# Triangular block inversion in an RWKV scan: the running inverse transposed by TensorE and ScalarE in place of VectorE

### Which function is being tuned?

```python
def wkv_scan(s0, r, w, k, v, kk, a, reverse):
    def step(S, inp):
        r_t, w_t, k_t, v_t, kk_t, a_t = inp
        sa = jnp.einsum('bhvk,bhk->bhv', S, -kk_t)
        S = S * w_t[:, :, None, :] + sa[..., None] * (kk_t * a_t)[:, :, None, :] + v_t[..., None] * k_t[:, :, None, :]
        return S, jnp.einsum('bhvk,bhk->bhv', S, r_t)
    xs = tuple(jnp.moveaxis(z, 1, 0) for z in (r, w, k, v, kk, a))
    s_fin, ys = lax.scan(step, s0.astype(jnp.float32), xs, reverse=reverse)
    return s_fin, jnp.moveaxis(ys, 0, 1)
```

### What does the change do?

In levels 1 to 4 the two VectorE transposes of X are taken out, with their semaphore. In their place stands what level 5 had already: TensorE multiplies X by the identity into a turn bank, after the work of `between(q, lv, 1)`, and ScalarE copies the bank into XTM. The second product of the next level waits for ScalarE's copy. ScalarE's extra copy into XO stays with level 5 alone.

```diff
--- before.py
+++ after.py
@@ -355,7 +355,6 @@
         fill_taken = sem("fill_taken")
         turn_ready = sem("turn_ready")
         turn_taken = sem("turn_taken")
-        x_turned = sem("x_turned")
         begun = sem("begun")
         state_ready = sem("state_ready")
         gn_ready = sem("gn_ready")
@@ -752,7 +751,7 @@
                     S, first = mats[q % 2], UNITS[q][0]
                     fa, la = half_of(first), half_of(1 - first)
                     pe.wait_ge(begun, q + 1)
-                    last_x = [None, None]
+                    last_x, t_at = [None, None], None
                     for lv in range(1, LEVELS - 1):
                         p_at = fills[0]
                         for hf in range(2):
@@ -767,8 +766,8 @@
                         last_x = [fills[0], fills[0] + 1]
                         for hf in range(2):
                             b = open_fill(p_at + hf)
-                            if lv > 1:
-                                pe.wait_ge(x_turned, 8 * q + 2 * (lv - 2) + hf + 1)
+                            if t_at is not None:
+                                pe.wait_ge(turn_taken, t_at + hf + 1)
                             for h4 in range(4):
                                 for i in range(2):
                                     kp = half_of(i)
@@ -776,17 +775,16 @@
                                                    start=True, stop=True)
                             mm.then_inc(fill_ready, 1)
                         between(q, lv, 1)
-                        if lv == LEVELS - 2:
-                            t_at = turns[0]
-                            for hf in range(2):
-                                b = open_turn()
-                                pe.wait_ge(fill_taken, last_x[hf] + 1)
-                                for h4 in range(4):
-                                    for i in range(2):
-                                        kp = half_of(i)
-                                        mm = pe.matmul(ps[kp, b, h4 * HD:(h4 + 1) * HD], S[XM][kp, hf, h4, :], ident[kp, kp],
-                                                       start=True, stop=True)
-                                mm.then_inc(turn_ready, 1)
+                        t_at = turns[0]
+                        for hf in range(2):
+                            b = open_turn()
+                            pe.wait_ge(fill_taken, last_x[hf] + 1)
+                            for h4 in range(4):
+                                for i in range(2):
+                                    kp = half_of(i)
+                                    mm = pe.matmul(ps[kp, b, h4 * HD:(h4 + 1) * HD], S[XM][kp, hf, h4, :], ident[kp, kp],
+                                                   start=True, stop=True)
+                            mm.then_inc(turn_ready, 1)
                         between(q, lv, 2)
                     lv, p_at = LEVELS - 1, fills[0]
                     for hf in range(2):
@@ -1367,14 +1365,14 @@
                     for lv in range(1, LEVELS):
                         between(q, lv, 0)
                         between(q, lv, 1)
-                        if lv == LEVELS - 2:
+                        if lv < LEVELS - 1:
                             for hf in range(2):
                                 xT = turned()[:, 0:256].rearrange("p (h m) -> p h m", h=4)
                                 la = slice(HD - HD * UNITS[q][0], P - HD * UNITS[q][0])
-                                act.activation(mats[q % 2][XO][la, hf], xT[la], ACT.Copy)
+                                if lv == LEVELS - 2:
+                                    act.activation(mats[q % 2][XO][la, hf], xT[la], ACT.Copy)
                                 act.activation(mats[q % 2][XTM][:, hf], xT, ACT.Copy)\
                                    .then_inc(turn_taken, 1)
-                        if lv < LEVELS - 1:
                             between(q, lv, 2)
 
             def last_norm():
@@ -1983,10 +1981,6 @@
                         between(q, lv, 0)
                         for hf in range(2):
                             tt(S[XM][:, hf], S[XM][:, hf], four_blocks(filled()), ALU.subtract).then_inc(fill_taken, 1)
-                        if lv < LEVELS - 2:
-                            for hf in range(2):
-                                dve.wait_ge(fill_taken, fills[0] - 1 + hf)
-                                dve.transpose(S[XTM][:, hf], S[XM][:, hf]).then_inc(x_turned, 1)
                         between(q, lv, 1)
                         between(q, lv, 2)
                     for hf in range(2):
```

### Where does the old version spend its time?

The page is one execution under the profiler, slowest core; times in us unless marked ns, Lnnn a source line. Parts: engine busy times, 40 slices in busy tenths (PEclk is TensorE's granted clock), DMA queues, the critical chain, the costliest instruction groups (busy, mean ns, idle before and its releaser), DMA issues.

```text
span 3214.1 us, 51582 instructions
## 1 busy us (share of the span) xinstructions
PE 3105.5 (97%) x20122; PEld 2717.6 (85%) x20122; DVE 2019.0 (63%) x4322; ACT 1139.6 (35%) x1544; POOL 11.2 (0%) x23
## 2 busy tenths in 40 slices
PE   7989989999999999999999979999999999999998
PEld 4966658999999998888887966999999998888887
DVE  2875645587878536656666564487878725665566
ACT  3611104354544532222223353345454532222222
POOL 0000000000000000000000000000000000000000
PEclk8999989999999999999999999999999999999999
DMA  6345514456565766666663303356565675666763
GB/s 227 111 155 191 198 33 138 133 190 206 181 213 182 256 196 214 202 232 215 212 235 123 118 14 138 117 176 220 170 227 174 227 246 180 224 222 208 237 206 132
DMA packets 280789, 584.95 MB, mean 182 GB/s; under 512 B 17616, under 2 KB 181584, under 8 KB 274208
## 3 DMA queue, kind: packets, MB, share of 16 engines
q1 hardware_dynamic: 139808, 424.38, 39.8%
q10 hardware_dynamic: 139008, 151.00, 14.2%
q0 software_dynamic: 1792, 7.01, 0.6%
HBM read 478.77 MB, written 103.55 MB: 181 GB/s over the span
## 4 chain that ended last, share of the span: by engine, by line
PE 89%; DVE 7%; DMA 2%; ACT 1%; issue 1%; SPq 0%; ACTq 0%; DVEq 0%
PE ps L1137 33%; PE ps L575 13%; PE ps L577 13%; PE ps L576 13%; PE ps L1113 4%; DVE arena L1546 3%; PE ps L653 3%; DMA ring<-in_ada 2%; PE ps L548 1%; PE ps L636 1%; DVE w_lo L1546 1%; PE ps L1086 1%; PE ps L775 1%; PE ps L763 1%; PE ps L722 1%
## 5 line engine op out<-in xcount | busy, mean ns | idle before, releaser
L1546 DVE TENSOR_TENSOR w_lo<-ring,w_hi 128x1024 fp32r<-128x1024 f32 x568 | 692.3, 1220 | 342.3 <-ACT w_hi L1206 341.5
L575 PE MATMUL ps<-hT_hi,w_hi 128*128 128x384 f32 x2576 | 872.6, 339 | 0.3 <-ACT arena L1474 0.3
L576 PE MATMUL ps<-hT_lo,w_hi 128*128 128x384 f32 x2576 | 860.8, 334 | 0.0
L577 PE MATMUL ps<-hT_hi,w_lo 128*128 128x384 f32 x2384 | 797.1, 334 | 0.0
L1206 ACT ACTIVATE w_hi<-ring 128x1024 fp32r<-128x1024 f32 x370 | 391.7, 1060 | 982.7 <-PE ps L577 783.1
L1137 PE MATMUL ps<-w_hi,ga_hi 128*128 128x512 f32 x1512 | 596.5, 395 | 0.0
L1137 PE MATMUL ps<-w_lo,ga_hi 128*128 128x512 f32 x1512 | 596.5, 395 | 0.0
L1137 PE MATMUL ps<-w_hi,ga_lo 128*128 128x512 f32 x1512 | 596.5, 395 | 0.0
L1546 DVE TENSOR_TENSOR arena<-arena 128x512 bf16<-128x512 bf16 (+7 forms) x943 | 429.3, 514 | 104.2 <-PE ps L1113 94.4
L575 PEld LDWEIGHTS ps<-hT_hi,w_hi 128*128 128x128 f32 x2576 | 483.5, 188 | 3.6 <-issue 3.1
L1494 ACT ACTIVATE w_hi<-ring 128x1024 fp32r<-128x1024 f32 x224 | 238.2, 1063 | 697.9 <-PE ps L1137 628.5
(11 more groups left out here) (301 smaller groups left out, 2189.5 us busy)
## 6 DMA issues: line engine op xcount, KB each, us to landing
ring<-in_u SPq DMA_DIRECT2D x256, 512.0 KB, 3.7
ring<-in_v SPq DMA_DIRECT2D x256, 512.0 KB, 3.3
ring<-in_ada SPq DMA_DIRECT2D x96, 512.0 KB, 4.8
act_dram<-arena SPq DMA_DIRECT2D x256, 192.0 KB, 3.9
g_dram<-arena ACTq DMA_DIRECT2D x48, 1024.0 KB, 4.2
arena<-g_dram ACTq DMA_DIRECT2D x32, 1536.0 KB, 9.5
arena<-act_dram ACTq DMA_DIRECT2D x32, 1536.0 KB, 15.2
ring<-in_mix_in SPq DMA_DIRECT2D x42, 512.0 KB, 3.3
```

The lines of the kernel that those rows point to most:

```text
L575: pe.matmul(out, hi[:, c, :], hT_hi[:, c, :], start=(c == 0), stop=False)
L576: pe.matmul(out, hi[:, c, :], hT_lo[:, c, :], start=False, stop=False)
L577: mm = pe.matmul(out, lo[:, c, :], hT_hi[:, c, :], start=False, stop=(c == DC - 1))
L1546: return dve.tensor_tensor(out, a, b, op)
```

### What were the times without the change?

| | |
|---|---|
| median of 3 runs | 3215.89 us (3209.43 to 3217.86) |
| profiled execution: time / span | 3215.89 us / 3214.1 us |
| PE busy | 3105.5 us (97%) |
| VectorE (DVE) busy | 2019.0 us (63%) |
| ScalarE (ACT) busy | 1139.6 us (35%) |
| mean HBM traffic | 181 GB/s |

### Faster or slower?

The edit cost 0.64% of the run time.

The changed kernel takes 3229.1 us (median of 6), the kernel before 3210.84 us (median of 6): 1.0064 times as long, 95% interval 1.0045 to 1.0084, so slower by 14 to 27 us.

The account below looks back on a forecast made before the run. TensorE was taken to bound most of the block inversion stage; 26 us of passes, less 3 returned and 6 absorbed, plus 1 of new waits, gave +18 us, about 3234 us; predicted 3233 us, range 3222 to 3246.

Parts of the forecast that it names:

- TensorE bounds the stage, VectorE's transposes are hidden, about 3 us come back: Block inversion, 181 to 430 us: of some 18 us of removed VectorE transposes, 3 us return, mainly in the first unit.
- The passes add 24 x 1.1 = 26 us: Block inversion, 24 levels: identity passes of about 1.1 us each stand in TensorE's order ahead of the next level's product.
- 5 to 6 us fall into waits that TensorE has anyway: Over the stage: passes partly fill TensorE's waits, 2.5 us on streamed tiles and 2.4 us in one output loop.
- New waits of 1 to 2 us, among them for ScalarE's copy: Last unit, first level, without filler ahead of the passes, or where ScalarE's short convolution work precedes its copy: 1 to 2 us.
- The sum, +18 us: Whole kernel: 26 - 3 - 6 + 1 = +18 us, so about 3234 us; slower given 0.81.
- The other side, no slower at about 3213 us: Passes fill TensorE's idle and hidden waits while VectorE's 18 us come off; within 0.3% given 0.14, faster 0.05.

### Why the prediction came out right in its sum, and where it was off

The stage is the block inversion of six scan units, from the first unit's first level product to the last unit's first solution product. The cause of the slowdown: levels 1 to 4 of the six units got 24 pairs of identity passes on TensorE, 26 us at 1.1 us a pair, in the order of the engine that bounds the stage, while the VectorE work that they replace had been hidden. Of the 26 us, 16 to 18 remained in the kernel's time; the rest fell mostly into waits that TensorE had anyway. Two runs take each side alone: without the transposes and without the passes the stage went from 263.3 to 260.2 us; with both, to 275.4; with the change it takes 274.0. With every pass of these levels done twice it took 291.6.

- *TensorE bounds the stage, VectorE's transposes are hidden, about 3 us come back.* The first two held; what came back was 1.5 to 3.2 us of 18. With the transposes taken out and nothing put in, the stage took 260.2 us, against 263.3 and 261.6 in two profiles of the kernel before, the middle four units 175.4 against 175.5 and 174.6, and the whole kernel 3211.98 us, as before. In the first unit, which lost 1.5 us, TensorE's longest wait for VectorE fell from 2.66 to 2.00 us; its granted clock over that unit was 1.00 instead of 0.96, which the prediction did not have.
- *The passes add 24 x 1.1 = 26 us.* Each pair measures 1.10 to 1.15 us in the trace. In the middle four units they are 17.6 us, and the units became 8.6 us longer.
- *5 to 6 us fall into waits that TensorE has anyway.* This term was mis-sized: over the middle four units alone it is 8 to 9 us. Of the output loops' waits the prediction counted one line, 2.4 us in the stage; a second line had 1.6 more, and all 4.0 are gone in the changed kernel. Of the tile stream's waits it counted the idle time between matmuls, 2.5 us. The waits also sat inside the matmul records on streamed tiles, where the profile calls TensorE busy; the prediction named such hidden waits where it argued the opposite outcome, and gave them nothing in its sum. In the middle units these 256 records took 42.1 us (40.6 in a second profile) before and 38.1 after, so 2.5 to 4.0 us less, and in two units of the kernel before they fell from 21.2 to 16.7 us when each load was cut to an eighth. With the loads cut, the change cost 6.9 us in these two units instead of 4.6 to 5.0. A row of the trace of before pointed there: TensorE's weight loads waited 12.3 us for tiles in the stage, and 5.6 after the change. The Trainium skill, "Perfetto Trace Analysis", section "Identifying the Most-Contended Engine", says that matmul busy time is no good measure of how near TensorE is to its limit, as pipelined instructions look smaller in a trace; this trace agrees on the measure, though here the records were too large: 4.5 of the 82.1 us busy in the two units were waits for tiles.
- *New waits of 1 to 2 us, among them for ScalarE's copy.* No such cost was found for ScalarE: with the passes added but the products fed by VectorE's transposes, the middle units took 184.35 us, against 184.13 with the change. Of the 9.4 us that TensorE waits ahead of the identity passes, 6.0 us stood before ahead of the next level's first product (4.8) and of level 5's own passes (1.2). The other 3.4 us are new, and the waits ahead of a level's second product fell from 4.9 to 2.9 us: 1.4 us net, the size forecast, for VectorE and not for ScalarE.
- *The sum, +18 us.* The medians moved by 18.3 us, from 3210.84 to 3229.1; against the kernel before as it ran beside the later experiments (3213.14 us) it is 16.0. The traces show less: the stage grew by 10.7 us in one pair of profiles, by 12.5 against a second profile of the kernel before. The profiled execution of the changed kernel was among its fastest, 3223.9 us, 5 us under its median, and only 8.0 us over the profiled one of the kernel before: the stretch ahead of the stage, where nothing was changed, happened to be 3.5 us shorter (173.67 against 177.20 us). Part of the gap is clock: unit 6, the last, took 43.97 us at 0.80 before and 45.19 at 0.89 after, but 40.81 at 0.88 in the kernel before with cut loads, which unit 6 does not use (DMA share 0.01 in both). So at like clock unit 6 cost 4.4 us by this pair, as much as its four pairs of passes, and 2.8 us by another (43.17 at 0.84 in the second profile of the kernel before, 45.95 at 0.85 in the changed kernel with cut loads). With that the stage's rise is 12 to 15 us (first unit 0.9, middle four 8.6 to 9.5, last 2.8 to 4.4). Where the rest lies, 1 to 6 us of the 16 to 18, was not traced. So the sum was met in part by luck: a waits term that was too small by several us, and a rest that the traces do not place.
- *The other side, no slower at about 3213 us.* That needed the waits to take in all 26 us. In the middle units they took about half. Doubling the passes cost another 11.1 us there, of 15.1 us of further records.

The Trainium skill, "VectorE: DVE Perf Modes", section "The three transpose paths", says that VectorE's transpose works in blocks of 32 x 32 only, and its "Rules for kernel authors" call it the fastest for such blocks. The trace agrees on the cost: 0.77 us a pair on VectorE, against 1.1 us on TensorE and then 0.85 us on ScalarE. The limit of 32 itself no run here shows; X's blocks in levels 1 to 4 hold at most 32 tokens. Besides the length of the work, the slack of its engine counts: from 186 to 402 us of the kernel before VectorE was busy 135 of 216 us, TensorE 205.

### What carries over to other kernels?

Before moving work between engines, ask which of them is waited for in that very stretch: here 0.77 us on an engine with slack was nearly free, and 1.1 us on the bounding engine cost about half of its length where other work surrounded it, and nearer two thirds (16 to 18 of 26 us) over the whole kernel, since only the rest was made up, mostly by waits that the engine had anyway. To size what the waits can take in, look inside the busy records too: compare the shortest time of a group of matmuls with its time where its operands arrive late, and read the waits of the weight loads beside those of the matmuls. And test both sides alone, taking the old work out and putting the new work in beside it; together they settle how much of a change's cost is what it added and how much it got back for what it removed.

### What had not been expected of the hardware

TensorE's clock fell after a wait in one kernel and not in the other. Early in the first unit of the kernel before, TensorE waits for VectorE; behind that wait its products run longer than the same products do later (start, us; idle before in brackets):

```profile
...
186.05 1.15 PE L775 MATMUL ps<-arena,hslab 64*64 64x64 f32 x32 [2.66 <-DVE arena L1546]
...
187.13 1.69 PE L722 MATMUL ps<-arena 64*128 64x128 f32 x16
...
202.69 1.16 PE L722 MATMUL ps<-arena 64*128 64x128 f32 x16
...
```

The windows of that stretch and of the 6 us behind it, before, then after:

```profile
...
177.20:186.00 8.80, 4.42 (x106) 3.15 (x104) 8.69 (x13) 2.44 (x5) 0.00 (x0) 1.00 0.18 56
186.00:192.00 6.00, 5.95 (x82) 3.90 (x84) 5.86 (x16) 2.43 (x5) 0.00 (x0) 0.72 0.23 95
...
```

```profile
...
173.67:182.00 8.33, 5.49 (x142) 4.24 (x142) 8.23 (x11) 3.16 (x7) 0.00 (x0) 1.00 0.03 6
182.00:188.00 6.00, 4.73 (x92) 3.42 (x90) 5.85 (x15) 3.01 (x7) 0.00 (x0) 1.00 0.46 171
...
```

TensorE was busy 4.42 of 8.80 us, with a last wait of 2.66 us, and the granted clock was 0.72 in the next 6 us, a mean of stretches at 2.4 and at 1.2 GHz; 16 records of line 722 took 1.69 us there and 1.16 us later. A second profile of the kernel before shows 0.74 in the same place. With the identity passes TensorE was busy 5.49 of 8.33 us, and the clock stayed at 1.00. It also stayed at 1.00 where the transposes had only been taken out; there the longest wait was 2.00 us. That the passes as such keep the clock up is not shown: with the transposes and the passes both in, it was 0.88 over the first 9 us of the stage. In the first unit, then, part of what the passes cost is hidden by the clock that the kernel before lost: the unit grew by only 0.9 us (43.83 to 44.72) for 4.4 us of passes, but by 2.4 against the kernel without transposes and passes (42.33), which ran it at 1.00 as well.
